# Decoder layer on eight cores: the third tile's rows transposed on TensorE, the convolution's copies made tile by tile, half of w_in loaded earlier

### What is the reference?

```python
def rmsnorm(x, g):
    xf = x.astype(jnp.float32)
    y = xf * lax.rsqrt(jnp.mean(xf * xf, axis=-1, keepdims=True) + RMS_EPS)
    return (y * g.astype(jnp.float32)).astype(x.dtype)

def reference(x, mem, ...):          # x (4, 4096, 1024) float32
    h = x
    mn = rmsnorm(mem, mem_norm_g)
    hn = rmsnorm(h, norm_mix_g)
    z = hn @ w_in + b_in             # w_in (1024, 2048)
    za, zg, zu, zv = jnp.split(z, [512, 1024, 1536], axis=-1)
    a = za * jax.nn.sigmoid(zg)
    a = causal_depthwise_conv(a, conv_w, conv_b)     # width 31, 512 channels
    conv_out = jax.nn.silu(layernorm(a, conv_ln_g, conv_ln_b))
    u = jax.nn.gelu(zu)
    v = layernorm(jax.nn.gelu(zv), gm_ln_g, gm_ln_b)
    gm_out = u * (causal 128x128 mixing of v per head and chunk, + b_s)
    h = h + jnp.concatenate([conv_out, gm_out], axis=-1) @ w_out
    h = h + cross_attention(rmsnorm(h, norm_xa_g), mn, xa_wq, xa_wkv, xa_wo)
    h = h + swiglu(rmsnorm(h, norm_ffn_g), ffn_w_gate_up, ffn_w_down)
    return rmsnorm(h, final_norm_g)
```

### What does the change do?

The third tile's rows (8 to 11) are transposed by TensorE in the midst of the second tile, as the first eight are, so that four DMA transposes are left. The copies into `win` go out in three parts: the blocks of tiles 0 and 1 after the second tile, those of tile 2 after the third, the rest at the end; the memory of `win` holds nothing else before. The first half of `w_uv` is loaded once TensorE has transposed rows 4 to 7, the second half once rows 12 to 15 are transposed. The block matrices are no longer copied into zeroed tiles, a quarter of the partitions at a time: the whole of `tc` is multiplied by a column of zeros and ones, once for each half of the columns, for two of the four by ScalarE and for the others by VectorE. The gain of the first norm is not loaded by a broadcast DMA: it comes as 8 rows of 128 beside the identity, is split into three bf16 parts, and is spread to all partitions by TensorE. The mask for the mixing weights is loaded once and not eight times. Table loads and the halo's statistics are placed earlier.

```diff
--- before.py
+++ after.py
...
 
 
 def rows1(k, g):
-    return k.hs1[g % 2] if g < 4 else k.hs1w[(g - 4) % 8]
+    return k.hs1[g % 2] if g < 4 else k.hs1w[g - 4 if g < 12 else g - 8]
 
...
 
-    k.xhalo = tile("xhalo", R4 + 16 * KB, [128, D], F32)
-    k.wst_f = tile("wst_f", R4 + 20 * KB, [128, 8, 128], F32)
-    k.mask_f = tile("mask_f", R4 + 24 * KB, [128, 8, 128], F32)
-    k.hsh = tile("hsh", R4 + 28 * KB, [128, D], BF16)
+    k.xhalo = tile("xhalo", R4 + 8 * KB, [128, D], F32)
+    k.mask_f = tile("mask_f", R6 + 21 * KB, [128, 128], F32)
...
-def windows(eng, k, g):
...
     last = 16 * (NT1 - 1)
-    eng.wait_ge(k.aT.sem, k.aT.count(NT1 - 2, 1))
-    own_block(0, 2, 0, last, k.ld_win01[g])
+    if part == "first":
+
+        eng.wait_ge(k.aT.sem, k.aT.count(NT1 - 3, 1))
+        own_block(0, 2, 0, last - 16, k.ld_win01[g])
+        block_before(0, 2, 1, last - 15, k.ld_win01[g])
+        return
+    if part == "third":
+        eng.wait_ge(k.aT.sem, k.aT.count(NT1 - 2, 1))
+        own_block(0, 2, last - 16, last, k.ld_win01[g])
+        block_before(0, 2, last - 15, last + 1, k.ld_win01[g])
+        return
     eng.wait_ge(k.aT.sem, k.aT.count("halo"))
-    block_before(0, 2, 0, last + 1, k.ld_win01[g])
+    block_before(0, 2, 0, 1, k.ld_win01[g])
     for c in range(2):
         eng.wait_ge(k.aT.sem, k.aT.count(NT1 - 1, c))
         block_before(c, 1, last + 1, 64, k.ld_win2[c][g])
...
@@ -357,9 +371,9 @@
     def rows(g):
         sp.dma_start(out=k.h[:, g, :], in_=k.x_d[g * 128:(g + 1) * 128, :]).then_inc(k.ld_x[g], 16)
 
+    sp.dma_start(out=k.idg[:], in_=k.idg_d).then_inc(k.ld_idg, 16)
     rows(0)
     rows(1)
-    sp.dma_start(out=k.gb1[:], in_=k.g_mix_d.partition_broadcast(128)).then_inc(k.ld_gb1, 16)
     rows(2)
     rows(3)
     sp.dma_start(out=k.vec[:], in_=k.vec_d).then_inc(k.ld_vec, 16)
@@ -369,12 +383,14 @@
     sp.wait_ge(k.ld_win["q1"], 16)
     rows(6)
     rows(7)
-
-    for g in range(8, NSUB):
+    windows(sp, k, 0, "first")
+
+    for g in range(12, NSUB):
         sp.wait_ge(k.hs.sem, k.hs.count(0, g))
-        sp.dma_start_transpose(out=k.hnT1[:, :, g * 128:(g + 1) * 128], in_=rows1(k, g)[:]).then_inc(k.tr_x[g - 8], 16)
-
-    windows(sp, k, 0)
+        sp.dma_start_transpose(out=k.hnT1[:, :, g * 128:(g + 1) * 128], in_=rows1(k, g)[:]).then_inc(k.tr_x[g - 12], 16)
+
+    windows(sp, k, 0, "third")
...
 def pool_program(pool, k):
     w_in_v = k.w_in_d.rearrange("(k p) n -> p k n", p=128)
-    pool.dma_start(out=k.identb[:], in_=k.ident_d).then_inc(k.ld_ident, 16)
...
@@ -486,38 +501,40 @@
     for g in range(12, NSUB):
         rows(g)
     pool.dma_start(out=k.tc[:], in_=k.tz_d[:, 0:2]).then_inc(k.ld_tz[0], 16)
-    pool.dma_start(out=k.wst_f[:], in_=k.wst_d).then_inc(k.ld_wst, 16)
+    pool.wait_ge(k.gsplit.sem, k.gsplit.count(2))
+    pool.dma_start(out=k.wsT_t[:], in_=k.wst_d).then_inc(k.ld_wst, 16)
     pool.dma_start(out=k.mask_f[:], in_=k.mask_d).then_inc(k.ld_mask, 16)
     pool.dma_start(out=k.kc_t[:], in_=k.bs_d).then_inc(k.ld_bs, 16)
     pool.dma_start(out=k.bv[:], in_=k.bv_d.partition_broadcast(128)).then_inc(k.ld_bv, 16)
-    for i in range(2):
-        pool.memset(k.tbd_t[i][:].rearrange("p r c t -> p (r c t)").bitcast(F32), 0.0).then_inc(k.zero.sem, k.zero.hit(i))
+
     pool.memset(k.ones_b[:], 1.0).then_inc(k.ones.sem, k.ones.hit())
 
+    for g in range(4, 8):
+        b, n = k.r1.find("A1", g)
+        pool.wait_ge(b.full, n + 1)
+    pool.dma_start(out=k.w_uv[:, 0:4, :], in_=w_in_v[:, 0:4, 1024:2048]).then_inc(k.ld_win["uv0"], 16)
+
+    pool.wait_ge(k.rstd.sem, k.rstd.count("halo"))
+    pool.wait_ge(k.hs.sem, k.hs.count(0, 0))
+    i = pool.tensor_scalar(out=k.xhalo[0:32, :], in0=k.xhalo[0:32, :], scalar1=k.stath[0:32, 8:9], scalar2=None, op0=ALU.mult)
+    i.then_inc(k.hsx.sem, k.hsx.hit("scaled"))
+    pool.wait_ge(k.hsx.sem, k.hsx.count("scaled"))
+
+    b, n = k.r1.find("A1", 2)
+    pool.wait_ge(b.full, n + 1)
+    i = pool.tensor_tensor(out=k.hsh[0:32, :], in0=k.xhalo[0:32, :], in1=k.gb1[0:32, :], op=ALU.mult)
+    i.then_inc(k.hsx.sem, k.hsx.hit("gained"))
+    windows(pool, k, 1, "first")
+
+    pool.wait_ge(k.tbda.sem, k.tbda.count(0, 1))
+    pool.dma_start(out=k.tc[:, 0], in_=k.tz_d[:, 2]).then_inc(k.ld_tz[1], 16)
+    windows(pool, k, 1, "third")
+    pool.wait_ge(k.tbd.sem, k.tbd.count(1, 1))
+    pool.dma_start(out=k.tc[:, 1], in_=k.tz_d[:, 3]).then_inc(k.ld_tz[2], 16)
     for i in range(4):
         pool.wait_ge(k.tr_x[i], 16)
     pool.dma_start(out=k.w_uv[:, 4:8, :], in_=w_in_v[:, 4:8, 1024:2048]).then_inc(k.ld_win["uv1"], 16)
-
-    pool.wait_ge(k.tbd.sem, k.tbd.count(0, 3))
-    pool.dma_start(out=k.tc[:, 0], in_=k.tz_d[:, 2]).then_inc(k.ld_tz[1], 16)
-
-    pool.wait_ge(k.rstd.sem, k.rstd.count("halo"))
-    pool.wait_ge(k.ld_gb1, 16)
-    i = pool.tensor_scalar(out=k.xhalo[0:32, :], in0=k.xhalo[0:32, :], scalar1=k.stath[0:32, 8:9], scalar2=None, op0=ALU.mult)
-    i.then_inc(k.hsx.sem, k.hsx.hit("scaled"))
-    pool.wait_ge(k.hsx.sem, k.hsx.count("scaled"))
-    i = pool.tensor_tensor(out=k.hsh[0:32, :], in0=k.xhalo[0:32, :], in1=k.gb1[0:32, :], op=ALU.mult)
-    i.then_inc(k.hsx.sem, k.hsx.hit("gained"))
-    for i in range(4, 8):
-        pool.wait_ge(k.tr_x[i], 16)
-    pool.dma_start(out=k.w_uv[:, 0:4, :], in_=w_in_v[:, 0:4, 1024:2048]).then_inc(k.ld_win["uv0"], 16)
-
-    pool.wait_ge(k.hs.sem, k.hs.count(0, NSUB - 1))
-    pool.wait_ge(k.hsx.sem, k.hsx.count("gained"))
-    pool.memset(k.tbd_t[2][:].rearrange("p r c t -> p (r c t)").bitcast(F32), 0.0).then_inc(k.zero.sem, k.zero.hit(2))
-    pool.wait_ge(k.tbd.sem, k.tbd.count(1, 3))
-    pool.dma_start(out=k.tc[:, 1], in_=k.tz_d[:, 3]).then_inc(k.ld_tz[2], 16)
-    windows(pool, k, 1)
+    windows(pool, k, 1, "last")
...
-    pe.wait_ge(k.ld_ident, 16)
+    pe.wait_ge(k.idb.sem, k.idb.count())
+
+    pe.wait_ge(k.gsplit.sem, k.gsplit.count(2))
+    for hf in range(2):
+        b, n = k.r1.take("gain", hf)
+        for j in range(4):
+            sel = k.identb[0:8, 4 * hf + j:4 * hf + j + 1].broadcast_to([8, 128])
+            for m in range(3):
+                i = pe.matmul(b.t[:, j * 128:(j + 1) * 128], lhsT=sel, rhs=k.g8b[m][0:8, :], start=(m == 0), stop=(m == 2))
+        i.then_inc(b.full, 1)
...
         for s in range(4):
-            if t < 2:
+            if t < 3:
                 made(k.r1, "A1", 4 * t + s)
             else:
-                pe.wait_ge(k.tr_x[4 * t + s - 8], 16)
+                pe.wait_ge(k.tr_x[s], 16)
...
         for c in range(3 if t == 0 else 0, 4):
@@ -694,6 +720,9 @@
             glu_value(t, c)
             if t == 0:
                 A1(1, 3)
+            if t == 1 and c in (1, 2):
+                A1(2, 2 * c - 2)
+                A1(2, 2 * c - 1)
...
@@ -724,9 +753,12 @@
         for b, n in four:
             if n:
                 pe.wait_ge(b.out, n)
-        pe.wait_ge(k.tbd.sem, k.tbd.count(ch, 3))
+        if ch in (0, 2):
+            pe.wait_ge(k.tbda.sem, k.tbda.count(ch, 1))
+        else:
+            pe.wait_ge(k.tbd.sem, k.tbd.count(ch, 1))
         for g in range(2):
-            pe.wait_ge(k.ld_win01[g], 32)
+            pe.wait_ge(k.ld_win01[g], 80)
             pe.wait_ge(k.ld_win2[ch][g], 32)
...
+    def spread(ch, m):
+
+        if k.tbda.n:
+            act.wait_ge(k.tbda.sem, k.tbda.n)
+        i = act.activation(out=k.tbd_t[ch][:, :, :, 32 * m:32 * m + 32], in_=k.tc[:, 0, :, :, :],
+                           func=AF.Identity, scale=k.vec[:, 37 + m:38 + m])
+        i.then_inc(k.tbda.sem, k.tbda.hit(ch, m))
...
     square1(0)
+    finish(0, 0, 1)
     square1(1)
-    finish(0, 0, 2)
+    finish(0, 1, 2)
     square1(2)
     finish(0, 2, 3)
...
+    act.wait_ge(k.ld_xh, 16)
+    act.wait_ge(k.stat.sem, k.stat.n)
+    i = act.activation(out=k.junk1[0:32, :], in_=k.xhalo[0:32, :], func=AF.Square, accum_out=k.stath[0:32, 0:1])
+    i.then_inc(k.stat.sem, k.stat.hit("halo"))
     finish(0, 8, 12)
+    finish_h(0, 1, "halo", 32)
     for c in range(4):
         sigmoid(1, c)
         square1(12 + c)
     finish(0, 12, 16)
...
+
+            if t == 2 and c < 2:
+                act.wait_ge(k.ld_tz[0], 16)
+                spread(0, c)
+            elif t == 3 and c < 2:
+
+                if c == 0:
+                    act.wait_ge(k.ld_tz[1], 16)
+                    act.wait_ge(k.stat.sem, k.stat.n)
+                    act.wait_ge(k.hs.sem, k.hs.count(0, NSUB - 1))
+                    full(k.r1, "halo")
+                spread(2, c)
...
-    dve.wait_ge(k.ld_gb1, 16)
-
+    i = dve.memset(k.stath[:, 0:1], 1.0)
+    i.then_inc(k.one.sem, k.one.hit())
+
+    dve.wait_ge(k.ld_idg, 16)
+    i = dve.tensor_copy(out=k.identb[:], in_=k.idg[:, 0:128])
+    i.then_inc(k.idb.sem, k.idb.hit())
+    for m in range(3):
+        src = k.idg[0:8, 128:256] if m == 0 else k.g8r[m - 1][0:8, :]
+        if m > 0:
+            dve.wait_ge(k.gsplit.sem, k.gsplit.count("rest", m))
+        i = dve.tensor_copy(out=k.g8b[m][0:8, :], in_=src)
```

(127 more changed lines are left out.)

### What does the profiler show before the change?

How to read it: one execution, slowest core, us unless ns; L and a number is a source line. 1 busy time by engine, 2 the same in 40 slices (tenths; PEclk the granted TensorE clock), 3 DMA queues, 4 the chain that set the end, 5 groups by cost and what they waited for, 6 DMA issues and landing times.

```text
span 858.8 us, 12508 instructions; the slowest of 8 cores (844.9 to 858.8 us)
## 1 busy us (share of the span) xinstructions
PE 801.3 (93%) x4119; PEld 383.5 (45%) x4192; DVE 440.6 (51%) x675; ACT 292.7 (34%) x575; POOL 86.7 (10%) x100
## 2 busy tenths in 40 slices
PE   1869889999999979999999999999999999999996
PEld 1424464444466434444444444444444444444443
DVE  2487476788746746676633323333233333325447
ACT  3482166567863534443111111111111111134444
POOL 6004232462000010000100001000010000000000
PEclk9998879999999989999999999999999999999999
DMA  9999933009792797454790008500085000002114
GB/s 193 287 214 156 211 62 66 1 2 194 135 168 44 130 158 126 79 111 78 116 162 1 1 1 122 99 1 1 1 123 99 1 0 1 1 1 98 50 73 172
DMA packets 86303, 75.98 MB, mean 88 GB/s; under 512 B 60928, under 2 KB 69376, under 8 KB 86112
## 3 DMA queue, kind: packets, MB, share of 16 engines
q0 software_dynamic: 21440, 42.11, 28.1%
q1 hardware_dynamic: 64800, 33.06, 17.9%
HBM read 82.01 MB, written 8.39 MB: 105 GB/s over the span
## 4 chain that ended last, share of the span: by engine, by line
PE 83%; DMA 8%; issue 3%; DVE 3%; ACT 2%; SPq 1%; POOL 1%; DVEq 0%; ACTq 0%; POOLq 0%
PE psA L601 40%; PE psB L601 39%; DMA sb_w_glu<-w_in 2%; DMA sb_hnT<-sb_hs 2%; DMA sb_h<-x 1%; DMA sb_win<-sb_aTT 1%; SPq L375 1%; PE psA L837 1%; PE psB L837 1%; ACT sb_junk L959 1%; PE psA L734 0%; PE psB L734 0%; PE psA L864 0%; DVE sb_ytmp L1421 0%; PE psB L864 0%
## 5 line engine op out<-in xcount | busy, mean ns | idle before, releaser
L1504 DVE TENSOR_TENSOR sb_h<-psB,sb_h 128x512 f32<-128x512 f32 x111 | 75.8, 690 | 63.9 <-PE psB L601 63.9
L959 ACT ACTIVATE sb_junk<-sb_h 128x1024 bf16<-128x1024 f32 x63 | 66.5, 1055 | 73.1 <-DVE sb_h L1504 53.6
L1637 DVE TENSOR_TENSOR sb_hmid<-psA,sb_sg 128x512 bf16<-128x512 f32 x45 | 31.1, 691 | 116.0 <-PE psA L601 106.3
L1207 ACT ACTIVATE sb_sg<-psB 128x512 f32<-128x512 f32 x44 | 26.3, 597 | 174.0 <-PE psB L601 168.8
L601 PE MATMUL psB<-sb_wd,sb_hmid 128*128 128x512 bf16 x353 | 85.0, 379 | 0.3
L601 PE MATMUL psA<-sb_hnT,sb_wu 128*128 128x512 bf16 x354 | 84.4, 379 | 0.4
L1207 ACT ACTIVATE sb_sg<-psA 128x512 f32<-128x512 f32 x44 | 26.2, 597 | 170.3 <-PE psA L601 170.3
L601 PE MATMUL psA<-sb_hnT,sb_wg 128*128 128x512 bf16 x346 | 82.3, 379 | 1.5 <-DMA sb_hnT<-sb_hs 1.1
L601 PE MATMUL psA<-sb_wd,sb_hmid 128*128 128x512 bf16 x339 | 82.3, 379 | 1.4 <-DVE sb_hmid L1637 1.1
L1637 DVE TENSOR_TENSOR sb_hmid<-psB,sb_sg 128x512 bf16<-128x512 f32 x43 | 29.7, 691 | 104.4 <-PE psB L601 101.2
L601 PE MATMUL psB<-sb_hnT,sb_wg 128*128 128x512 bf16 x344 | 82.4, 379 | 0.4
(11 more groups left out here) (192 smaller groups left out, 945.1 us busy)
## 6 DMA issues: line engine op xcount, KB each, us to landing
out<-sb_yb SPq DMA_DIRECT2D x15, 512.0 KB, 2.6
sb_h<-x SPq DMA_DIRECT2D x8, 512.0 KB, 12.8
sb_h<-x POOLq DMA_DIRECT2D x8, 512.0 KB, 37.1
sb_wg<-ffn_w_gate_up POOLq DMA_DIRECT2D x2, 1536.0 KB, 14.4
sb_wu<-ffn_w_gate_up POOLq DMA_DIRECT2D x2, 1536.0 KB, 22.1
sb_wd<-ffn_w_down POOLq DMA_DIRECT2D x2, 1536.0 KB, 28.7
sb_w_glu<-w_in POOLq DMA_DIRECT2D x4, 512.0 KB, 23.1
sb_w_uv<-w_in POOLq DMA_DIRECT2D x2, 1024.0 KB, 10.5
```

Of the source, the lines that this page charges most:

```text
L959: i = act.activation(out=junk[:], in_=k.h[:, g, :], func=AF.Square, accum_out=k.stat_t[:, si, g:g + 1])
L1207: act.activation(out=k.sgb[m % 2][:], in_=b.f32(), func=AF.Silu).then_inc(b.out, 1)
L1504: i = dve.tensor_tensor(out=k.h[:, g, hf * 512:(hf + 1) * 512], in0=b.f32(), in1=k.h[:, g, hf * 512:(hf + 1) * 512], op=ALU.add)
L1637: dve.tensor_tensor(out=k.hmid[i % 2][:, c, :], in0=b.f32(), in1=k.sgb[m % 2][:], op=ALU.mult).then_inc(b.out, 1)
```

### How fast was the old version?

| what | value |
|---|---|
| median of 3 runs | 858.88 us (858.26 to 888.13) |
| the profiled execution's own time | 859.84 us |
| its span on the slowest core (core 0) | 858.8 us |
| spans of the eight cores | 844.9 to 858.8 us |
| PE (TensorE matmul) busy | 801.3 us, 93% |
| DVE (VectorE) busy | 440.6 us, 51% |
| ACT (ScalarE) busy | 292.7 us, 34% |
| DMA from 0 to 120 us | 23.38 MB, mean 195 GB/s |

### What was predicted before the run?

In the first 120 us the DMA engines are full and TensorE waits for them. Gains of 3, 4, 3, 1 to 2 and about 1 us, less perhaps 1, sum to about 11 us: 848 us, range 841 to 856.

### What happened to the run time?

Run time went down by 0.56%.

The changed kernel takes 854.22 us (median of 6 runs). Against 858.57 us for the kernel before, timed on the same chip, the ratio is 0.9944 with a 95% interval of 0.9923 to 0.9965. It is faster by about 4.8 us (0.0056 of 858.57), less than half of the 11 us that were forecast. Executions in which some cores ran at a lower granted clock (one of these six, 1004.92 us) are left out of every ratio, and where too few others were left only the profiled execution's time is given. The mean over all eight cores moves less than the slowest: from 851.5 to 848.4 us in the two profiles (means of the eight spans).

A forecast was written before the change was run, and what follows sets the result against it.

The forecast's parts named there:

- most copies sent earlier and to half of w_in out of their way: Convolution's 4.2 us wait for the copies into win: should fall to about 1 us, 3 us gained.
- the third tile's start: 6.0 us wait for DMA transposes before the third tile's products: replaced by about 2.4 us of TensorE transposes, 3 us gained.
- the added work of VectorE and ScalarE: Counted against the gain: more work for VectorE, 15.8 us busy of 19.9 in the second tile, and ScalarE, perhaps 1 us.
- The clock: Behind the third tile's wait TensorE runs slow, mean clock 0.86, stretch 21.5 us against 13.87; without the gap 4 us back.
- The lighter start: Start of the kernel: no broadcast gain and a smaller mask should give 1 to 2 us.
- The shorter spreading: Spreading of the block matrices, made shorter: should give about 1 us.

### Why the gain was less than half of what was forecast

**The main cause of what was measured.** The gain comes from the convolution, which no longer waits for its input: the mean wait over the cores fell from 4.5 to 0.5 us. The wait was for the last copies into `win` on GpSimd's DMA queue, behind what stood ahead of them there. In the kernel before, copies of 384 KB took 3.8 to 4.9 us to land on SyncE's queue and 11.2 to 14.1 us on GpSimd's, over the eight cores. This is core 0 (KB, us from issue to landing):

```profile
sb_win<-sb_aTT SPq DMA_DIRECT2D x1, 384.0 KB, 4.7
sb_win<-sb_aTT POOLq DMA_DIRECT2D x1, 384.0 KB, 13.4
```

The forecast put this down to most copies sent earlier and to half of w_in out of their way, 3 us; it measured 4.0. Only the first reason holds. These are the loads of w_uv in the kernel before and in the changed one (core 1, GpSimd by its timeline):

```profile
61.14 0.79 POOL L499 DMA_DIRECT2D sb_w_uv<-w_in  x1 [44.92 <-DMA sb_hnT<-sb_hs1w]
78.32 0.82 POOL L513 DMA_DIRECT2D sb_w_uv<-w_in  x1 [10.17 <-DMA sb_hnT<-sb_hs1w]
```

```profile
42.34 0.77 POOL L515 DMA_DIRECT2D sb_w_uv<-w_in  x1 [30.12 <-PE psA L630]
80.11 0.75 POOL L536 DMA_DIRECT2D sb_w_uv<-w_in  x1 [2.34 <-DVE sb_aTT L1416]
```

The load that was moved, from 61 to 42 us, had landed before the other was issued and was not in the way; the other stands ahead of the last copies in both kernels. What the change took from behind it is a load of `tc` (512 KB, compact block matrices) and 776 KB of copies; 8 KB were left. With the half that now loads early put there too, all else as changed, so that both halves stood ahead of the last copies, the wait was back at 4.4 us and the time at 856.64 us, within measurement of the kernel before (ratio 0.9992, 0.9975 to 1.0008). With the copies not made early, 392 KB behind the last load, the wait was 2.3 us. So the wait goes with what the queue holds from that load up to the last small copies: 1032 KB 0.5 us, 1416 KB 2.3, 2056 KB 4.4, and 2312 KB in the kernel before 4.5. How much of the gain is the early copies' alone is shown only in part, 1.8 of the 4.0 us.

**The step that failed: the third tile's start.** The forecast took the 6.0 us wait for DMA transposes as time that transposes on TensorE would free, and counted 3 us gained. The wait did vanish, and yet the third tile starts 2.5 us later (62.2 to 64.7 us, mean of the cores), 2.0 us of it lost in the second tile. That wait was only the last link of a chain: squares of rows 8 to 11 on ScalarE, their scale factors, four scalings on VectorE, then transposes. The transposes got shorter (from the end of the last scaling to the third tile 7.3 before, 5.5 after), while two earlier links got longer, because the same change moved the halo's work into them (the halo is 32 rows ahead of the core's own, which the causal convolution reaches back to). On ScalarE the halo's square stands ahead of the scale factors: from the first of the four squares to the first scaling it takes 8.0 us in place of 6.8. On VectorE the four scalings take 7.6 us in place of 5.1 while GpSimd scales the halo's rows. This is core 1 of the changed kernel, ScalarE, VectorE and GpSimd by their timelines:

```profile
46.82 1.06 ACT L1061 ACTIVATE sb_junk<-sb_xhalo 32x1024 bf16<-32x1024 f32 x1
...
49.28 0.20 ACT L996 ACTIVATE sb_lnr<-sb_stat 128x4 f32<-128x4 f32 x1
```

```profile
49.89 3.34 DVE L1368 SCALAR_TENSOR_TENSOR sb_hs1w<-sb_h,sb_rstd,sb_gb 128x1024 bf16<-128x1024 f32 x2 [4.39 <-ACT sb_rstd L999]
...
54.63 4.09 DVE L1368 SCALAR_TENSOR_TENSOR sb_hs1w<-sb_h,sb_rstd,sb_gb 128x1024 bf16<-128x1024 f32 x2
```

```profile
50.42 3.46 POOL L519 TENSOR_SCALAR sb_xhalo<-sb_xhalo,sb_stath 32x1024 f32<-32x1024 f32 x1 [7.31 <-ACT sb_stath L1008]
54.10 2.34 POOL L525 TENSOR_TENSOR sb_hsh<-sb_xhalo,sb_gb 32x1024 bf16<-32x1024 f32 x1 [0.21 <-POOL sb_xhalo L519]
```

GpSimd's two operations lie on the two pairs of scalings, and the pairs take 3.34 and 4.09 us. In the kernel before, core 1 with GpSimd idle has 2.48 and 2.44:

```profile
46.85 2.48 DVE L1289 SCALAR_TENSOR_TENSOR sb_hs1w<-sb_h,sb_rstd,sb_gb 128x1024 bf16<-128x1024 f32 x2 [3.22 <-ACT sb_rstd L967]
...
50.73 2.44 DVE L1289 SCALAR_TENSOR_TENSOR sb_hs1w<-sb_h,sb_rstd,sb_gb 128x1024 bf16<-128x1024 f32 x2
```

With the halo's rows scaled by ScalarE, their gain left out and GpSimd idle, the four scalings took 5.1 us again and the second tile 19.1 us in place of 21.5; with ScalarE's part moved back as well it took 17.7 us. So the cause is shown. The forecast had put 1 us in all against itself for the added work of VectorE and ScalarE. The Trainium skill has the rule, in SBUF — State Buffer, Who interferes with whom: a VectorE instruction with two SBUF inputs contends with a GpSimd instruction that reads SBUF. The scaling reads the rows and the gain from SBUF; this case's trace agrees, with single scalings of 1.27 us alone and up to 2.90 us beside GpSimd.

**And the start alone would not have been the end.** With all of the halo's work moved back, the second tile took 3.7 us less than in the changed kernel, and the convolution started no earlier (96.2 against 96.0 us; 853.71 us). TensorE then waited 3.2 us for the halo's rows on GpSimd, and on three of eight cores 2.9 to 5.6 us more for the DMA transposes of rows 12 to 15, for which core 3 waits 5.1 us in the changed kernel already. Only with neither the slowing nor the late halo (scaled on ScalarE) did the convolution start at 92.6 us; there too two cores waited for those transposes, core 3 for 6.3 us, and the slowest core sets the time. The forecast had no second limit behind the first.

**The transposes on TensorE were needed all the same.** With rows 8 to 11 transposed by DMAs again the second tile took 28.6 us in place of 21.5, the third started at 70.6 us and the kernel took 860.3 us, more than before (ratio 1.003, 1.0014 to 1.0046). From the last scaling to the third tile it took 12.6 us, where the kernel before took 7.3; the load of half of w_uv ran there, but that it is the reason was not isolated. So the parts of the change are not gains that can be counted one by one.

**The clock, 4 us forecast, 1.9 measured.** The reasoning was right: behind the gap the products ran slow (0.45 us each), in the changed kernel the third tile has no gap at its start and runs at a granted clock of 1.00, the full 2.4 GHz. But the size was read off a stretch of 21.5 us that ran past the tile's end and that was set beside a tile without the halo's products. The third tile itself took 18.4 us (mean of the cores) and now takes 16.5: 15.6 to 16.4 on seven cores, and 21.2 on core 3, its wait included. A part was lost again in the second tile, whose clock is 0.92 on core 1: after two gaps of 1.5 us sixteen products took 5.30 us, where sixteen take 3.61 at the full clock.

**The lighter start, 1 to 2 us forecast, nothing measured.** The second tile starts at 43.2 us where it was 42.7 (means of the cores); in the five other kernels, with the same start, it was 41.7 to 42.1. So the difference is within what one profile differs from another, and no gain can be read from it.

**The shorter spreading, 1 us forecast, 1.6 measured.** VectorE spreads the last block matrix in the midst of the convolution, ahead of the next results that it moves out of PSUM, and TensorE waited 1.2 to 2.2 us for these on each core before. Four copies of 32 partitions took 3.01 us, two multiplications of all 128 take 1.57 us, and TensorE's wait there is 0.6 us at most on any core. No run has this part alone.

```profile
109.39 3.01 DVE L1346 COPY sb_tbd<-sb_tc 32x2048 bf16<-32x2048 bf16 x4
```

```profile
101.21 1.57 DVE L1424 TENSOR_SCALAR sb_tbd<-sb_tc,sb_vec 128x2048 bf16<-128x2048 bf16 x2
```

**What the slowest core hid.** All rows of the forecast are core 0's, the slowest. Its convolution started at 102.6 us where the mean of the cores was 99.3, because its start was 1.6 us later than the mean (first products at 24.95 against 23.39 us) and its stages longer. The core that is slowest after the change is another one, core 1 (core 7 is as long), and by its rows for another reason. Its convolution starts at 94.4 us, before the mean of 96.0; it loses time by its waits in attention, where rows and weights go through DMA transposes (TensorE from 265 to 400 us, core 1 of the changed kernel):

```profile
PE psA L618 <- DMA sb_hnT<-sb_hs: 6.7, 2, 4.7
PE psB L618 <- DMA sb_PT<-sb_P: 2.4, 1, 2.4
```

Between the first product with w_uv and the end, the mean core loses 1.8 of the 4.9 us, nearly all in attention. From the first product with `B` to the end of the last, single cores of the changed kernel differ by up to 10.5 us in length (107.0 to 117.5 us; 106.8 to 113.6 before), and no run tells whether the change has a part in it. That stays open.

### What carries over to other kernels?

A wait names only the last link of a chain. Before counting it as a gain, follow the chain back to the link that would come second, and look at what the same change adds to those earlier links: here a GpSimd operation put beside VectorE's critical scalings took back what a shorter transpose gave. Look, too, for what stands next in line behind the wait that goes (here the fourth tile's transposes), and on several cores: the slowest core's rows mix its own bad luck with the kernel's. And before a transfer is said to stand in the way, look at what stands in its place after the change: here one half of w_uv stood there before and after.

### What did the runs show of the hardware?

- A copy of 8 KB on GpSimd's DMA queue took 17.8 us to land behind two loads of 1 MB and 12.2 us behind one (cores 6 and 1); a copy of the same size on SyncE's queue took 8.2 and 7.0 us in the same two profiles.
- Four DMA transposes of 128 rows took 7.3 us from the last scaled row to the first product in the kernel before, and 12.6 us in a kernel in which half of w_uv and the first copies into `win` were under way (means of the cores).
- A scaling of 128x1024 on VectorE took 1.27 us with GpSimd idle and up to 2.90 us in the changed kernel while GpSimd worked on 32x1024 elements. One that began 0.5 us before GpSimd's operation still took 1.28 us (core 1).
